# Index dot products as two fp32r matmuls on split operands, issued inside four index-query tiles

**Profile.** How to read it: one execution, slowest core, us unless ns; L and a number is a source line. 1 busy time by engine, 2 the same in 40 slices (tenths; PEclk the granted TensorE clock), 3 DMA queues, 4 the chain that set the end, 5 groups by cost and what they waited for, 6 DMA issues and landing times.

```text
span 2309.1 us, 45560 instructions
## 1 busy us (share of the span) xinstructions
PE 2260.3 (98%) x18034; PEld 2200.4 (95%) x18034; DVE 1508.6 (65%) x2080; ACT 1017.2 (44%) x1280; POOL 1035.3 (45%) x791
## 2 busy tenths in 40 slices
PE   8989999999999999989999999999999999999997
PEld 7959899999999999989999999999999999999996
DVE  5378635555555653687777777777767766766686
ACT  5241223223222332466666666666543334444454
POOL 3514333333333554545554444555454455544553
PEclk9999999999999999999999999999999999999998
DMA  6524233333333444357776667776876666655632
GB/s 235 153 58 123 69 84 91 91 88 89 90 86 93 131 148 129 101 152 200 205 202 193 195 191 195 199 206 199 281 242 228 206 213 213 224 184 184 208 109 84
DMA packets 470752, 367.85 MB, mean 159 GB/s; under 512 B 18162, under 2 KB 436146, under 8 KB 470066
## 3 DMA queue, kind: packets, MB, share of 16 engines
q1 hardware_dynamic: 456082, 346.85, 50.5%
q10 hardware_dynamic: 14512, 18.79, 2.5%
HBM read 287.80 MB, written 77.80 MB: 158 GB/s over the span
## 4 chain that ended last, share of the span: by engine, by line
PE 62%; issue 17%; POOL 13%; DVE 4%; DMA 2%; ACT 1%; SPq 0%; POOLq 0%; ACTq 0%; DVEq 0%
PE psum L706 33%; PE psum L670 28%; POOL w_lo L635 13%; PE psum L703 1%; DMA w_raw<-in_w_in_dram 1%; DVE a_lo L1604 0%; DMA raw<-in_w_down_dram 0%; DMA x_in<-in_x_prompt_dram 0%; POOL w_lo L606 0%; DVE a_lo L1822 0%; DMA xr<-x_transposed 0%; DVE xr L1594 0%; DVE ndiag L2205 0%; DVE x_lo L2024 0%; DVE w_lo L1960 0%
## 5 line engine op out<-in xcount | busy, mean ns | idle before, releaser
L635 POOL TENSOR_TENSOR w_lo<-raw,w_hi 128x512 fp32r<-128x512 f32 x512 | 669.1, 1334 | 651.5 <-ACT w_hi L1350 640.2
L706 PE MATMUL psum<-bs,w_hi 128*128 128x260 f32 x3584 | 646.3, 283 | 3.0 <-DVE xr L2077 1.4
L606 POOL TENSOR_TENSOR w_lo<-w_raw,w_hi 128x512 fp32r<-128x512 f32 (+1 forms) x268 | 354.2, 1344 | 592.0 <-ACT w_hi L1153 592.0
L670 PE MATMUL psum<-a_hi,w_hi 128*128 128x260 f32 (+2 forms) x2016 | 584.9, 290 | 7.3 <-DVE a_lo L1604 2.7
L670 PE MATMUL psum<-a_hi,w_lo 128*128 128x260 f32 (+2 forms) x2016 | 577.4, 286 | 0.0
L670 PE MATMUL psum<-a_lo,w_hi 128*128 128x260 f32 (+2 forms) x2016 | 575.8, 286 | 0.0
L706 PEld LDWEIGHTS psum<-bs,w_hi 128*128 128x128 f32 x3584 | 552.2, 188 | 4.4 <-issue 2.7
L706 PE MATMUL psum<-bs,w_lo 128*128 128x260 f32 x1792 | 506.0, 282 | 0.0
L670 PEld LDWEIGHTS psum<-a_hi,w_hi 128*128 128x128 f32 (+1 forms) x2016 | 378.7, 188 | 13.0 <-DVE a_lo L1604 4.1
L670 PEld LDWEIGHTS psum<-a_lo,w_hi 128*128 128x128 f32 (+1 forms) x2016 | 378.5, 188 | 1.9 <-issue 1.9
L1153 ACT CAST w_hi<-w_raw 128x1024 fp32r<-128x1024 f32 (+1 forms) x134 | 139.5, 1042 | 542.6 <-PE psum L670 324.3
(11 more groups left out here) (328 smaller groups left out, 3571.3 us busy)
## 6 DMA issues: line engine op xcount, KB each, us to landing
raw<-in_w_up_dram SPq DMA_DIRECT2D x128, 512.0 KB, 6.2
raw<-in_w_down_dram SPq DMA_DIRECT2D x128, 512.0 KB, 5.1
bs<-hidden_blocks SPq DMA_DIRECT2D x56, 1040.0 KB, 7.9
w_raw<-in_w_in_dram SPq DMA_DIRECT2D x100, 512.0 KB, 3.7
hidden_blocks<-hc_hi SPq DMA_DIRECT2D x32, 910.0 KB, 4.6
hidden_blocks<-hc_lo SPq DMA_DIRECT2D x32, 910.0 KB, 8.7
w_raw<-in_w_out_dram SPq DMA_DIRECT2D x32, 512.0 KB, 3.9
x_transposed<-xr ACTq DMA_DIRECT2D x2, 2080.0 KB, 7.0
```

Of the source, the lines that this page charges most:

```text
L606: last = nc.gpsimd.tensor_tensor(w_lo[:, slot, part, 0:cols], w_raw[:, raw, part, 0:cols], w_hi[:, slot, part, 0:cols].bitcast(F32), ALU.s ...
L635: last = nc.gpsimd.tensor_tensor(w_lo[:, ring(n), part, :], raw[:, b, part, :], w_hi[:, ring(n), part, :].bitcast(F32), ALU.subtract)
L670: last_mm = nc.tensor.matmul(out[:, half, :], w[:, slot, k, 0:cols], a[:, k0 + k, tokens], start=(first and k == 0 and part == 0), stop=(l ...
L706: return nc.tensor.matmul(out, lhsT, rhs, start=start, stop=stop, skip_group_check=True)
```

**Timings so far.**

- median of 3 runs: 2313.0 us (2311.82 to 2313.63)
- the profiled execution: 2311.09 us
- its span in the profile: 2309.1 us
- TensorE matmuls busy: 2260.3 us (98%)
- VectorE busy: 1508.6 us (65%)
- ScalarE busy: 1017.2 us (44%)
- GpSimd busy: 1035.3 us (45%)
- chain that ended last: TensorE 62%, issue 17%, GpSimd 13%, VectorE 4%

**Reference program.**

```python
def block(args):
    qq, qqi, ww, pp = args
    s = jnp.einsum('bqhd,bkd->bqhk', qqi.astype(jnp.float32), kif)
    score = jnp.einsum('bqhk,bqh->bqk', jax.nn.relu(s), ww.astype(jnp.float32)) * (IDX_HEAD_DIM ** -0.5)
    causal = kpos[None, None, :] <= pp[None, :, None]
    score = jnp.where(causal, score, -jnp.inf)
    _, idx = lax.top_k(score, k_sel)
...
```

**Patch.** The index dot products take fp32r operands. Queries and keys are split into a high and a low part. For each head one tile of 128 rows holds the high query part in 64 rows and the low part in the other 64; the keys are stacked twice, high parts of the keys in all 128 rows of one tile, low parts in another. Two matmuls into the same bank then give (high + low) by high and (high + low) by low. VectorE makes the query parts after each index-query tile and the key parts after tile 3, and copies the sample queries tile by tile. 42 of the 48 dots are issued between k-tiles of the index-query tiles 4 to 7 (12, 12, 12 and 6), the last six between the steps of the sample stage. Half of the copies of the sample keys go to ScalarE, the sample's last product moves into the first attention-query tile, and the loads of key and value pages wait for the last dot, since the parts lie in their place. The loop over the index-query tiles is unrolled.

```diff
+DOTS, LATE_DOTS = IH * (QB - 1), (IH - 2) * (QB - 1)
+SLOTS_OF_DOTS = (2, 3, 4, 5, 6, 7, 9, 10, 11, 12, 13, 14)
+DOTS_AT = {t: {k: 12 * (t - 4) + n for n, k in enumerate(SLOTS_OF_DOTS)} for t in (4, 5, 6)}
+DOTS_AT[7] = {k: 36 + n for n, k in enumerate((2, 4, 6, 9, 11, 13))}
...
+        q_parts = at("q_parts", M0, [P, IH // 2, 2, NP_ - P], F32R)
+        k_parts = at("k_parts", M0 + 24576, [P, 2, NP_], F32R)
...
-        kit_o = at("kit_o", S0 + AM_OFFSET, [P, NP_])
...
+            for u in range(4):
+                qa_unit(0, u)
+            sp.wait_ge(s_is, DOTS)
...
-            with pe.Fori(0, 2) as i:
-                for u in range(2):
-                    tile(TILE_QI + 2 + 2 * i + u, TILE_QI + 2 + u, unit_of(TILE_QI + 2) + 4 * i + 2 * u,
-                         unit_of(TILE_QI + 2 + u), parts=LATER_TOKENS)
-            qi_tile(6)
-            qi_tile(7, between=turn_index_keys)
-
-
-
-            pe.wait_ge(s_kitd, 2)
-            j = 0
-            for h in range(IH):
-                for b in range(1, QB):
-                    if j >= 4:
-                        pe.wait_ge(s_rl, j - 3)
-                    if b == 1 and h == IH - 2:
-                        pe.wait_ge(s_evac, TILE_QA)
-                    mm(B[:, j % 4, 0:P * (b + 1)], qi[:, h // 2, b * P:(b + 1) * P],
-                       (kit, kit_o)[h % 2][:, 0:P * (b + 1)]).then_inc(s_is, 1)
-                    j += 1
+            qi_tile(2)
+            qi_tile(3, between=turn_index_keys)
+
+            def dot(j):
+
+                h, b = j // (QB - 1), j % (QB - 1) + 1
+                n = P * (b + 1)
+                if j == 0:
+                    pe.wait_ge(s_kitd, 2)
+                if b == 1:
+                    pe.wait_ge(s_qp, h + 1)
+                if j >= 4:
+                    pe.wait_ge(s_rl, j - 3)
+                q = q_parts[:, h // 2, h % 2, (b - 1) * P:b * P]
+                mm(B[:, j % 4, 0:n], q, k_parts[:, 0, 0:n], stop=False)
+                mm(B[:, j % 4, 0:n], q, k_parts[:, 1, 0:n], start=False).then_inc(s_is, 1)
+
+            def dots_in(t):
+
+                def ready(k):
+                    if k in DOTS_AT[t]:
+                        dot(DOTS_AT[t][k])
+                return ready
+
+            for t in range(4, 8):
+                qi_tile(t, ready=dots_in(t))
             pe.wait_ge(s_pi, 16 * NS * PAGES)
-            pe.wait_ge(s_qis, 1)
             for step in range(NS + 2):
+                if step in (3, 5):
+                    for j in range(LATE_DOTS + 3 * (step // 2 - 1), LATE_DOTS + 3 * (step // 2)):
+                        dot(j)
+                if step == 2:
+                    pe.wait_ge(s_qis, 1)
                 if step < NS:
                     if step >= 2:
                         pe.wait_ge(s_sk, step - 1)
+                        pe.wait_ge(s_kisa, KISA0 + step - 1)
                     for g in range(0, PAGES, 2):
                         last = turn(G[:, step % 2, g // 2 * P:(g // 2 + 1) * P],
                                     ipages[:, PAGES * step + g:PAGES * step + g + 2, :].rearrange("p a d -> p (a d)"), P)
...
                 if step >= 2:
                     b = step - 2
                     pe.wait_ge(s_sk, b + 1)
+                    pe.wait_ge(s_kisa, KISA0 + b + 1)
                     for half in range(2):
                         last = mm(G[:, 2 + half, 0:257], qis[:, P * b:P * b + P], kis[:, b % 2, half, :],
                                   start=(b == 0), stop=(b == NS - 1))
                     last.then_inc(s_ss, 1)
-            pe.wait_ge(s_rl, j)
-            pe.wait_ge(s_sr, 1)
-            for half in range(2):
-                last = mm(B[0:NS, half, 0:257], wis[:, :], relu_s[:, half, :])
-            last.then_inc(s_sw, 1)
-
-            with pe.Fori(0, 4) as i:
+
+            def sample_scores(k):
+
+                if k == 3:
+                    pe.wait_ge(s_rl, DOTS)
+                    pe.wait_ge(s_sr, 1)
+                    for half in range(2):
+                        last = mm(B[0:NS, half, 0:257], wis[:, :], relu_s[:, half, :])
+                    last.then_inc(s_sw, 1)
+
+            tile(TILE_QA, TILE_QA, unit_of(TILE_QA), unit_of(TILE_QA), ready=sample_scores)
+            tile(TILE_QA + 1, TILE_QA + 1, unit_of(TILE_QA + 1), unit_of(TILE_QA + 1))
+            with pe.Fori(1, 4) as i:
...
+            def dot_rectified(j):
+
+                n = P * (j % (QB - 1) + 2)
+                act.wait_ge(s_is, j + 1)
+                if j >= 2:
+                    act.wait_ge(s_ic, j - 1)
+                act_fn(relu_p[:, j % 2, 0:n], B[:, j % 4, 0:n], ACT.Relu).then_inc(s_rl, 1)
+
+            for n in range(unit_of(TILE_QI) + 6, unit_of(TILE_QI + 4) + 3):
                 high(n)
-
-            j = 0
-            for h in range(IH):
-                for b in range(1, QB):
-                    act.wait_ge(s_is, j + 1)
-                    if j >= 2:
-                        act.wait_ge(s_ic, j - 1)
-                    act_fn(relu_p[:, j % 2, 0:P * (b + 1)], B[:, j % 4, 0:P * (b + 1)], ACT.Relu).then_inc(s_rl, 1)
-                    j += 1
+            for t in range(4, 8):
+                for k in range(KT):
+                    if k % 8 == 0:
+                        high(unit_of(TILE_QI + t) + k // 8 + 3)
+                    if k in DOTS_AT[t]:
+                        dot_rectified(DOTS_AT[t][k])
+            high(unit_of(TILE_QA) + 3)
+            for b in range(NS):
+                act.wait_ge(s_st, b + 1)
+                if b >= 2:
+                    act.wait_ge(s_ss, b - 1)
+                nc.scalar.copy(kis[ID:P, b % 2, 1, 0:256], G[ID:P, b % 2, 0:256]).then_inc(s_kisa, 1)
+                if b in (2, 4):
+                    for j in range(LATE_DOTS + 3 * (b // 2 - 1), LATE_DOTS + 3 * (b // 2)):
+                        dot_rectified(j)
...
+            def query_parts(t):
+
+                dve.wait_ge(s_evac, TILE_QI + t + 1)
+                hi = []
+                for odd in range(2):
+                    rows_ = slice(odd * ID, odd * ID + ID)
+                    hi.append(step.mark(v.tensor_copy(q_parts[rows_, t, odd, :], qi[rows_, t, P:NP_])))
+                for odd in range(2):
+                    rows_, others = slice(odd * ID, odd * ID + ID), slice(ID - odd * ID, P - odd * ID)
+                    step.wait(hi[odd])
+                    v.tensor_tensor(q_parts[others, t, odd, :], qi[rows_, t, P:NP_],
+                                    q_parts[rows_, t, odd, :].bitcast(F32), ALU.subtract).then_inc(s_qp, 1)
+
+            def sample_queries(t):
+
+                for rows_ in (slice(0, ID), slice(ID, P)):
+                    v.tensor_copy(q4[rows_, t, :, 0], qi[0:ID, t, NP_:T])
+                    last = v.tensor_copy(q4[rows_, t, :, 1], qi[ID:P, t, NP_:T])
+                if t == IH // 2 - 1:
+                    last.then_inc(s_qis, 1)
+
+            def dot_added(j):
+
+                h, b = j // (QB - 1), j % (QB - 1) + 1
+                n = P * (b + 1)
+                dve.wait_ge(s_rl, j + 1)
+                if h == 0:
+                    ins = v.tensor_scalar(score[:, b - 1, 0:n], relu_p[:, j % 2, 0:n], wi[:, b, h:h + 1], None,
+                                          ALU.mult)
+                else:
+                    dve.wait_ge(s_ic, j - 2)
+                    ins = v.scalar_tensor_tensor(out=score[:, b - 1, 0:n], in0=relu_p[:, j % 2, 0:n],
+                                                 scalar=wi[:, b, h:h + 1], in1=score[:, b - 1, 0:n],
+                                                 op0=ALU.mult, op1=ALU.add)
+                ins.then_inc(s_ic, 1)
+
+            for t in range(8):
+                if t >= 4:
+                    for k in sorted(DOTS_AT[t]):
+                        dot_added(DOTS_AT[t][k])
+                if t >= 2:
+                    qi_taken(t)
+                query_parts(t)
+                sample_queries(t)
+                if t == 3:
+                    dve.wait_ge(s_kit, 2)
+                    n = step.mark(v.tensor_copy(k_parts[:, 0, :], B[:, 0, :]))
+                    v.tensor_copy(wis[:, :], B[:, 1, NS:2 * NS])
+                    v.tensor_copy(kit[0:ID, NP_:T], B[0:ID, 1, 0:NS]).then_inc(s_kitd, 1)
+                    step.wait(n)
+                    v.tensor_tensor(k_parts[:, 1, :], B[:, 0, :], k_parts[:, 0, :].bitcast(F32), ALU.subtract
+                                    ).then_inc(s_kitd, 1)
+                    dve.wait_ge(s_kvo, 32)
+
...
             for b in range(NS):
                 dve.wait_ge(s_st, b + 1)
                 if b >= 2:
                     dve.wait_ge(s_ss, b - 1)
                 v.tensor_copy(kis[0:ID, b % 2, 0, 0:256], G[0:ID, b % 2, 0:256])
-                v.tensor_copy(kis[ID:P, b % 2, 1, 0:256], G[ID:P, b % 2, 0:256])
                 v.tensor_copy(kis[0:ID, b % 2, 0, 256:257], kit[0:ID, NP_ + b:NP_ + b + 1]).then_inc(s_sk, 1)
-            dve.wait_ge(s_ic, j)
+                if b in (2, 4):
```

(43 more changed lines are left out.)

**Forecast.** TensorE was taken to set the pace where the change acts: 2313.0 - 17 (gross gain) + 4.5 (key-part wait) + 2.5 (tile 7 wait) = 2303 us, with 2296 to 2309 us in 8 of 10 cases.

**After the run.** The edit hardly moved the run time (+0.45%).

| | before | after |
|---|---|---|
| median of 6 runs each | 2312.82 us (2311.82 to 2313.63) | 2323.3 us (2321.79 to 2324.67) |
| ratio, 95% interval | | 1.0045 [1.0034, 1.0057] |
| span of the profiled execution | 2309.1 us | 2322.9 us |
| first matmul of the attention queries starts at | 170.46 us | 179.79 us |
| eviction of the first attention-query tile starts at | 182.4 us | 192.9 us |

The kernel became 10.5 us slower, and the same 10.5 us stand in the profile at the first eviction behind the changed stage. In the two profiled executions some 3 us more come later, in stretches that the change does not touch; the medians do not show them.

The account below looks back on a forecast made before the run.

Parts of the forecast that it names:

- VectorE holds the pace: Index-query tiles with dots: additions 7.4 us, with the parts some 11 us of VectorE, against about 12.5 us of TensorE per tile.
- TensorE's cost of the new dots: 48 index dots as 96 fp32r matmuls, on average 384 columns wide, at 0.175 us each: 16.8 us.
- The gain on TensorE: Lone index-dot stretch, 122 to 157 us: about 34 of 35 us go, 16.8 us come; gross gain 17 us.
- The wait for the key parts: First dot, after index-query tile 3: VectorE's chain of about 5.5 us, TensorE there after 1.1 us; wait of 4.5 us.
- The wait at tile 7: First dot of index-query tile 7 needs query parts of tile 6: wait of 2.5 us.
- the sample stage, left as even: Sample stage, 15 us: gains by copies shared with ScalarE, loses by last query parts and six late dots; net zero.
- The rival: Last four index-query tiles: copies stretched beside GpSimd, VectorE the pace, 4 to 5 us waiting each, 2316 us; slower by over 0.2%: 0.05.

**Why the prediction was wrong.**

The main cause of the 10.5 us by which the kernel became slower is that VectorE's operations on SBUF last up to seven times as long while GpSimd works (a copy 1.23 us in place of 0.17), and that the change puts such operations into a stage where GpSimd splits weights: some 22 us of new splits and copies (by their times with GpSimd spared), and the additions, which stood before where GpSimd was idle. VectorE falls behind, and TensorE waits for its results. With GpSimd's work in that stage cut to one column of 128 and nothing else changed, the changed kernel took 2303.1 us in place of 2323.3; the same cut in the kernel before gave 6.5 us, so about 14 us are the change's own. That 2303.1 us equals the forecast is luck: the kernel before took 2307.1 us with the same cut, so even then the change gives 4 us and not the 10 of the forecast.

- **The step that failed: VectorE holds the pace with about 11 us of work to 12.5 us of TensorE per tile.** It was added up from durations of 0.62 us that were read where GpSimd stood idle. In the changed kernel the 384-column addition took 0.89 us on the mean and the casts that make the high query parts 0.84 us in place of 0.37; VectorE was busy for 13.7 us of a tile with twelve dots, and the tile took 15.0 us. With GpSimd spared the sum came true: VectorE was busy for 10.1 us, and the tile took 12.8 us, set by TensorE.
- **TensorE's cost of the new dots was right.** The forecast gave 16.8 us for 96 matmuls, two to a dot; three dots took 1.05 us, so 48 take 16.8 us.
- **The gain on TensorE was about 14 us, not 17.** The forecast counted 34 of the 35 us of before as freed, but that stretch held 3 us of holes, and its granted clock was 0.95. With GpSimd spared in the kernel before, TensorE was busy for 31.2 us with the fp32 dots, and 31.2 - 16.8 = 14.4.
- **The wait for the key parts was put at 4.5 us, and was 8.4 us, after 3.5 us for a PSUM bank that VectorE had not yet emptied.** The forecast began VectorE's chain at the end of tile 3. It began long before: the query parts of tiles 0 and 1 start at 79.1 us, behind two multiplications that took 3.4 us instead of 1.4, and tile 3, whose matmuls end near 86.6 us, was evicted at 95.5 us. With GpSimd spared that eviction came at 85.3 us and the wait was 3.8 us.
- **The wait at tile 7 was put at 2.5 us and was 5.0 us; the sample stage, left as even, held a wait of 5.5 us near its start, where the kernel before waited 2.2 us.** The first fell to 1.2 us with GpSimd spared. The second stayed at 5.5 us there, but GpSimd was spared only up to the first attention-query tile: from 142.7 to 145.5 us it worked in full, and two subtractions for the query parts of tile 7 took 3.04 us in place of 1.14, as in the changed kernel. So some 1.9 us of the 5.5 are the stretch, which the 14 us leave out, and an estimated 3.6 us are the order on VectorE (eviction, query parts and sample queries of tile 7 before the sample keys). With fp32 dots between the k-tiles, where no query parts are made, the wait was 1.6 us.
- **The clock was left out.** Behind the waits the granted clock fell to 0.50 in 90 to 100 us, which is 1.2 of 2.4 GHz; matmuls of 392 columns then started every 0.33 us instead of 0.18. Busy time times the missing share of the clock, by stretches of 10 us, gives an estimate of some 9 us from 70 to 180 us, against 1.2 us before. TensorE's gate is described in the Trainium skill, "TensorE: Matmul & The Clock Gate", section "What's actually happening": low is the default, and work releases it. The trace agrees: the clock was 0.50 when TensorE started again at 90.1 us, after it had stood still for 3.5 us, and stayed at 0.50 through a stretch with 2.33 us of work in 10.
- **The rival was the right one, with the wrong chance.** The forecast named copies stretched to 1.4 us beside GpSimd, gave 2316 us for them, which is still within 0.2% of the time before, and put 0.05 on slower. It stretched only six copies a tile; additions and subtractions were stretched too, and the backlog began in the first tiles.

The balance in the profile: TensorE idles 26.4 us from 70 us to 180 us, where it idled 8.3 us from 70 to 170 us before (+18.1); the clock takes about 7.8 us more; the dots give 14.4 us back, and the sample's last product, about 1 us, has moved behind the start of the attention queries. The sum, +10.5 us, is an estimate; measured were 9.3 us by which that start moved.

The Trainium skill has the rule that the forecast needed. "SBUF — State Buffer", section "Who interferes with whom", says that VectorE and GpSimd share one pair of SBUF ports, which an instruction holds to its end while the other engine's stands still; that it concerns VectorE's copies and casts in a two-port mode and operations with two inputs in SBUF beside a GpSimd instruction that reads SBUF, as its subtractions here do; and that ScalarE never waits. The runs agree: the 8-column copy went from 0.17 to 1.23 us and ended with GpSimd's operation, the additions with two SBUF inputs, 0.48 to 0.75 us long, went up to 1.65 us, the eviction with one input in PSUM stayed at 0.56 to 0.57 us, and the same casts on ScalarE stayed within 507 to 514 ns.

Three further runs bound the rest. With fp32 dots issued between the k-tiles the kernel took 2311.1 us (2313.9 us before) and TensorE had no holes in the tiles with dots from 100 to 150 us, so the place of the dots does no harm. With the fp32r dots in one run behind the tiles it took 2317.4 us: three additions every 1.90 us then set the pace, close to the 1.93 us that three fp32 dots take, and the gain of fp32r is gone. So in the kernel before TensorE set the pace of the dots by 0.03 us in three of them. With the casts and the copies of the sample queries on ScalarE it took 2315.0 us.

What stays open: how much of the 14 us comes by the waits alone and how much by the clock that falls behind them; no run held the clock and left the waits. It also stays open how much of the 6.5 us of the kernel before is the stretch: 2.3 us of it was a wait for GpSimd's own results.

**What to carry to other kernels.**

Before work is added to an idle VectorE, look at what GpSimd does in the same stretch, and price copies, casts and two-input operations on SBUF from rows beside a busy GpSimd; one multiplication of 1.42 us beside a larger one of 0.48 us was the warning here. A matmul stream that is shortened gains nothing once it is shorter than what VectorE does with its results, unless other matmuls fill the difference: here 1.05 us of TensorE faced 1.90 us of additions per three dots. A chain of small operations must be followed from where its engine first falls behind, not from the tile at which its result is due.

**What the runs showed of the hardware that was not expected.**

- The stretch is not in proportion to the work: a copy of 64x8 grew from 0.17 to 1.23 us, one of 64x384 from 0.35 to 1.35 us; each grew by at most 1.0 to 1.1 us, while one GpSimd operation lasts about 1.3 us.
- GpSimd itself lost little: its pair of subtractions took 2.5 to 2.8 us after the change, and about 2.5 us before.
- Sparing GpSimd for some 90 us made even the kernel before 6.5 us faster (2307.1 us), though its VectorE was idle for most of that time. About 4 us came in the run of dots, whose start had stood behind stretched copies and multiplications, and 2.3 us by a wait for GpSimd's weight parts that fell away.
